# The own tiles 0 and 1 of a latent projection taken by halves, their loads on ScalarE's queue, in an eight-core attention layer

## The chip, the cores and the metric

One Trainium2 chip. The program runs on 8 cores, each with its own 256 query tokens (4 chunks of 64) and all 2048 tokens as keys, and there is no traffic between them. The metric is the device time in microseconds of the slowest core, median of several runs.

## What is computed

One layer of a streaming encoder with two attention groups that read the same normalised input. The part that the change touches is the latent projection of group A: each core computes `ckv` (128 columns) and `kr` (64 columns) for all tokens.

```python
u = rms_norm(h, pre_norm[i])
z = u @ w_in[i]
cq, ckv, kr, g_mla, q_s, k_s, v_s, g_swa = [z[..., bounds[t]:bounds[t + 1]] for t in range(len(SPLIT_SIZES))]
o_mla = mla_attention(cq, ckv, kr, mla_q_norm[i], mla_w_uq[i], mla_kv_norm[i], mla_w_ukv[i]) * jax.nn.silu(g_mla)
o_swa = swa_attention(q_s, k_s, v_s, swa_sinks[i], rel_bias) * jax.nn.silu(g_swa)
y = jnp.concatenate([o_mla, o_swa], axis=-1) @ w_out[i]
h = h + rms_norm(y, post_norm[i])
e = rms_norm(p[i] @ ple_proj[i], ple_norm[i])
h = h + jax.nn.sigmoid(h @ ple_gate[i]) * e
```

## The kernel before, in words

The 2048 tokens are 16 tiles of 128 (`lat 0` to `lat 15`). The first four (`SLOTS = 4`) hold the core's own chunks; they stand in `xs_raw`, the other twelve go through a ring of six in `x_raw`. A tile is [128 features, 8 feature blocks k, 128 tokens] in f32, 512 KB. Its latent product is a sum over the eight k: x as the stationary operand, the latent weights as the moving one (192 columns), into one PSUM bank.

The latent weights `w_lat_raw` (8 blocks of k, 768 KB) come in four parts of two blocks. ScalarE multiplies each block by the norm's gain in place (`lat_gain`, eight instructions), and `lat_gained` counts the blocks. Tiles come in two forms. A *whole* tile (`lat_whole`, the list `WHOLE`) multiplies f32 by f32. A *split* tile (`lat`) takes x and the weights as a high and a low part: ScalarE makes the high parts (`x_high`, `lat_high`), VectorE the low parts (`x_low`, `lat_low`). The trace counts two records to a matmul of a whole tile, so 16 to a tile, and 16 to a split tile too.

Beside the product, the squares of the own tiles are summed over the features: ScalarE squares a tile (`x_square`), VectorE adds the eight blocks in three steps (`sum_x`, lines 1086 to 1090) and TensorE adds over the partitions (`sum`, line 1454). From the four sums come the own tokens' rstd, turned by TensorE in `rstd_turn` (line 1509), and from it the normalised own input u in four parts (`u_scale`, `u_high`, `u_low`).

TensorE's order is written out by hand in `STEPS`: lat 0 to 3, bias, sum 0 to 3, lat 4, lat 5, rstd_turn, lat 6 to 13 and then the query projection `cq` with the rest. The orders of ScalarE, VectorE, GpSimd and SP come from `agenda`: it walks through that plan with assumed durations, gives every part a time (`add(time, part)`), and sorts. So a time in `agenda` only places an instruction among its engine's others; it runs in that order, and each engine waits in order for its semaphores.

Loads: SP's queue issues the four parts of `w_lat` with `gain` (4 KB) behind the first (lines 690 to 693), then own tiles 1 to 3, the identity, six tiles of `x_raw`, and later everything of the agenda. ScalarE's queue issues own tile 0 in two halves (lines 1047 and 1048), with the semaphores `first_here` and `own_here[0]`. Then ScalarE loads its table, scales the weights and goes through its agenda. TensorE starts with nine matmuls on ones (`WARM_UP`), waits in `lat_whole(0)` for the first half of tile 0, for each scaled block, and at k = 4 for the second half; a later tile waits for all of itself.

Of the kernel before, what the change touches and what calls it, by code (L numbers as in the profile page):

```python
# [32 lines left out]
KT = D // P  # L33
# [6 lines left out]
SLOTS = S // CH // CORES  # L40
# [27 lines left out]
WHOLE = (0, 1, 2, 3, 4, 6, 8, 10)  # L68
# [117 lines left out]
def agenda(banks):  # L186
# [89 lines left out]
    for half in range(2):  # L276
        add(start["lat", 3] + half, "lat_high", half)
        add(start["lat", 3] + 1 + half, "lat_low", half)
# [100 lines left out]
def layer(nc, a):  # L379
    with ExitStack() as ctx:  # L380
# [115 lines left out]
        first_here = sem("first_here")  # L496
# [130 lines left out]
        def _(sp):  # L627
# [62 lines left out]
            for j in range(KT // 2):  # L690
                sp.dma_start(w_lat_raw[:, 2 * j:2 * j + 2, :], a["w_lat"][:, 2 * j:2 * j + 2, :]).then_inc(lat_here[j], 16)
                if j == 0:
                    sp.dma_start(gain[:, :], a["gain"]).then_inc(gain_here, 16)
            for n in range(1, SLOTS):
                load_x(n)
# [113 lines left out]
        def _(act):  # L809
# [50 lines left out]
            def x_square(n):  # L860
                act.wait_ge(*x_arrived(n))
                if n == 0:
                    act.wait_ge(first_here, 16)
                if n >= SQ_SLOTS:
                    act.wait_ge(x_summed, n - SQ_SLOTS + 1)
                nc.scalar.activation(x_sq[:, n % SQ_SLOTS], x_tile(n), ACT.Square, scale=D ** -0.5).then_inc(x_squared, 1)  # L866
# [180 lines left out]
            act.dma_start(x_tile(0)[:, 0:KT // 2], a["xt"][0][:, 0:KT // 2]).then_inc(first_here, 16)  # L1047
            act.dma_start(x_tile(0)[:, KT // 2:KT], a["xt"][0][:, KT // 2:KT]).then_inc(own_here[0], 16)
# [350 lines left out]
        def _(pe):  # L1399
# [21 lines left out]

            def lat_whole(n):
                begin(("lat", n))
                if n == 0:
                    pe.wait_ge(first_here, 16)
                for k in range(KT):
                    if n == 0:
                        pe.wait_ge(lat_gained, k + 1)
                    if n or k == KT // 2:
                        pe.wait_ge(*x_arrived(n))  # L1430
                    ins = nc.tensor.matmul(banks["lat", n][:, 0:LAT], x_tile(n)[:, k, :], w_lat_raw[:, k, :], start=(k == 0),  # L1431
                                           stop=(k == KT - 1))
# [222 lines left out]
            run({**projections, "bias": bias_by_distance, "lat": lambda n: lat_whole(n) if n in WHOLE else lat(n), "rstd_turn": rstd_turn,  # L1655
# [110 lines left out]
```

## Time and profile before

| | |
|---|---|
| median of 3 runs | 237.81 us (237.27 to 240.1) |
| profiled execution, its own time | 238.21 us |
| its span (first to last instruction, slowest core, core 7) | 236.2 us |
| spans of the cores | 232.1 to 236.2 us |
| TensorE busy on core 7 | 223.4 us, 95% |
| VectorE, ScalarE, GpSimd busy | 73%, 66%, 19% |
| DMA | 40.20 MB in the span |

The profile is one execution of the program, shown for its slowest core unless a core is named. Times are from the start of the span. PE is TensorE (PEld its weight loads), DVE VectorE, ACT ScalarE, POOL GpSimd, SP the engine that issues most DMAs; a q behind the name is the engine's issuing queue. An arrow in brackets names what ended an engine's idle time. L and a number is the line of the kernel; many high and low parts and copies share a helper's line (811, 1068), so the tile names tell them apart. PEclk is the granted TensorE clock as a share of 2.4 GHz, and 0.5 is 1.2 GHz.

### The profile page before, as it was taken

The page shows a single profiled execution, that of the slowest core. Times are in us where ns is not written, and L with a number is a line of the kernel's source. Part 1 is how long each engine was busy: PE and PEld are TensorE (multiplying, and loading weights), DVE is VectorE, ACT ScalarE, POOL GpSimd, SP SyncE. Part 2 cuts the span into 40 slices and gives each one's busy share as a digit, 9 for nine tenths or more (in the row PEclk, how much of TensorE's full clock was granted, in tenths as well). Part 3 has the DMA queues.
Part 4 walks back from the last instruction along what each step waited for, and adds up shares of the span by engine and source line. Part 5 has one row for each costly group of instructions (what it writes and reads, how often), then busy time and mean ns, then how long its engine had stood idle before and what let it go on. Part 6 is the DMA issues. An engine that isn't in the chain of part 4 may idle for free.

```text
span 236.2 us, 3989 instructions; the slowest of 8 cores (232.1 to 236.2 us)
## 1 busy us (share of the span) xinstructions
PE 223.4 (95%) x1432; PEld 204.8 (87%) x1432; DVE 173.0 (73%) x289; ACT 156.5 (66%) x339; POOL 45.2 (19%) x76
## 2 busy tenths in 40 slices
PE   7699999999999959999988999999999999999993
PEld 6699999999989959999977889898888988888883
DVE  0083699855796776879999996886767778799345
ACT  2666777857877895999856784856867463567021
POOL 5000100000119155449370000000000004150000
PEclk9799999999999988999999999999999999999999
DMA  6999879986399999653004900001470378580013
GB/s 116 290 303 316 190 228 308 309 261 211 130 248 262 282 303 302 246 190 114 3 0 112 361 19 3 0 0 46 134 268 0 103 258 266 109 329 8 0 66 112
DMA packets 13651, 40.20 MB, mean 170 GB/s; under 512 B 1928, under 2 KB 3880, under 8 KB 13628
## 3 DMA queue, kind: packets, MB, share of 16 engines
q1 hardware_dynamic: 12624, 38.87, 53.5%
q10 hardware_dynamic: 816, 0.92, 1.4%
q0 software_dynamic: 192, 0.16, 0.4%
q8 instruction: 11, 0.18, 0.3%
q14 instruction: 8, 0.07, 0.1%
HBM read 38.50 MB, written 1.44 MB: 169 GB/s over the span
## 4 chain that ended last, share of the span: by engine, by line
PE 75%; DVE 10%; DMA 6%; ACT 5%; issue 3%; SPq 0%; DVEq 0%
PE bank L1407 16%; PE bank L1409 15%; PE bank L1408 15%; PE bank L1431 9%; PE bank L1444 8%; PE bank L1584 4%; DMA w_raw<-in_w_tiles 3%; DMA w_lat_raw<-in_w_lat 3%; DVE w_lo L1068 2%; PE bank L1509 2%; PE bank L1573 2%; PE bank L1572 2%; ACT w_hi L811 1%; DVE bank L1269 1%; DVE wt_lo L1068 1%
## 5 line engine op out<-in xcount | busy, mean ns | idle before, releaser
L1407 PE MATMUL bank<-u_hi,w_hi 128*128 128x256 f32 (+1 forms) x128 | 39.2, 306 | 3.3 <-DVE w_lo L1068 3.3
L1408 PE MATMUL bank<-u_lo,w_hi 128*128 128x256 f32 (+1 forms) x128 | 38.6, 301 | 0.0
L1409 PE MATMUL bank<-u_hi,w_lo 128*128 128x256 f32 (+1 forms) x128 | 38.5, 301 | 0.0
L811 ACT ACTIVATE w_hi<-w_raw 128x1024 fp32r<-128x1024 f32 x26 | 27.2, 1053 | 3.3 <-DMA w_raw<-in_w_tiles 3.3
L1407 PEld LDWEIGHTS bank<-u_hi,w_hi 128*128 128x128 f32 x128 | 25.0, 195 | 4.6 <-DVE w_lo L1068 4.0
L1068 DVE TENSOR_TENSOR w_lo<-w_raw,w_hi 128x1024 fp32r<-128x1024 f32 x20 | 25.2, 1268 | 3.1 <-ACT w_hi L811 2.9
L1409 PEld LDWEIGHTS bank<-u_hi,w_lo 128*128 128x128 f32 x128 | 25.1, 196 | 0.6
L1408 PEld LDWEIGHTS bank<-u_lo,w_hi 128*128 128x128 f32 x128 | 25.1, 196 | 0.6
L1444 PE MATMUL bank<-w_lat,x_hi 128*128 128x384 f32 x64 | 19.6, 367 | 0.2 <-issue 0.2
L811 ACT ACTIVATE wt_hi<-bank 128x512 fp32r<-128x512 f32 x18 | 10.6, 596 | 11.6 <-PE bank L1584 11.5
L1068 DVE TENSOR_TENSOR wt_lo<-bank,wt_hi 128x512 fp32r<-128x512 f32 x18 | 12.4, 689 | 5.6 <-ACT wt_hi L811 5.2
L1291 DVE TENSOR_REDUCE chunk_max<-bank 128x1 f32<-128x512 f32 x20 | 13.7, 684 | 3.0 <-PE bank L1573 2.9
L1431 PE MATMUL bank<-w_lat_raw,xs_raw 128*128 128x192 f32 x64 | 12.4, 359 | 2.7 <-ACT w_lat_raw L811 2.7
L1444 PE MATMUL bank<-w_lat,x_lo 128*128 128x192 f32 x64 | 15.0, 254 | 0.0
L1431 PEld LDWEIGHTS bank<-w_lat_raw,xs_raw 128*128 128x128 f32 x64 | 11.8, 212 | 3.3 <-DMA xs_raw<-in_xt 2.8
L811 ACT ACTIVATE x_hi<-x_raw 128x1024 fp32r<-128x1024 f32 x8 | 8.4, 1056 | 6.5 <-DMA x_raw<-in_xt 6.4
L1444 PEld LDWEIGHTS bank<-w_lat,x_hi 128*128 128x128 f32 x64 | 11.9, 188 | 0.4 <-issue 0.4
L1444 PEld LDWEIGHTS bank<-w_lat,x_lo 128*128 128x128 f32 x64 | 12.1, 191 | 0.0
L1086 DVE TENSOR_TENSOR x_sq<-x_sq 128x512 f32<-128x512 f32 x4 | 2.8, 688 | 12.2 <-ACT x_sq L866 12.2
L1407 PE MATMUL bank<-w_hi,mix_hi 128*128 128x512 f32 x28 | 11.3, 404 | 0.0
L1431 PE MATMUL bank<-w_lat_raw,x_raw 128*128 128x192 f32 x64 | 11.1, 327 | 0.0
L777 POOL COPY inv_wide<-row_inv 128x256 f32<-128x256 f32 x4 | 1.6, 399 | 49.4 <-DVE row_inv L1315 49.4
(260 smaller groups left out, 673.2 us busy)
## 6 DMA issues: line engine op xcount, KB each, us to landing
w_raw<-in_w_tiles SPq DMA_DIRECT2D x29, 512.0 KB, 5.9
x_raw<-in_xt SPq DMA_DIRECT2D x12, 512.0 KB, 11.4
rows<-in_x_rows SPq DMA_DIRECT2D x6, 512.0 KB, 7.7
rows_more<-in_x_rows SPq DMA_DIRECT2D x6, 512.0 KB, 7.2
xs_raw<-in_xt SPq DMA_DIRECT2D x3, 512.0 KB, 9.7
w_more_raw<-in_w_tiles SPq DMA_DIRECT2D x3, 512.0 KB, 4.5
w_spare_raw<-in_w_tiles SPq DMA_DIRECT2D x2, 512.0 KB, 4.5
x_own<-in_x_own SPq DMA_DIRECT2D x1, 1024.0 KB, 7.3
```

Of the source, the lines that this page charges most:

```text
L811: nc.scalar.activation(out, src, ACT.Copy, scale=scale).then_inc(done, 1)
L1068: nc.vector.tensor_tensor(out, src, f32(hi), ALU.subtract).then_inc(done, 1)
L1291: nc.vector.tensor_reduce(chunk_max[:, n, b:b + 1], banks[step][:, :], AX.X, ALU.max).then_inc(masked_max, 1)
L1407: nc.tensor.matmul(out, w_h, v_h, start=(first and i == 0), stop=False)
L1408: nc.tensor.matmul(out, w_h, v_l, start=False, stop=False)
L1409: ins = nc.tensor.matmul(out, w_l, v_h, start=False, stop=(last and i == len(triples) - 1))
L1431: ins = nc.tensor.matmul(banks["lat", n][:, 0:LAT], x_tile(n)[:, k, :], w_lat_raw[:, k, :], start=(k == 0), stop=(k == KT - 1))
L1444: ins = nc.tensor.matmul(out[:, 0:width], x, w_lat[:, k, 0:width], start=(k == 0 and width > LAT), stop=(k == KT - 1 and width > LAT))
L1509: ins = nc.tensor.transpose(banks[item][0:rows_out, n * P:(n + 1) * P], src, ident[:, :])
L1572: nc.tensor.matmul(out, q_r, k_rot[:, at], start=False, stop=False)
L1573: nc.tensor.matmul(out, q_m[0:ROPE + SLOTS], k_rot_lo[0:ROPE + SLOTS, at], start=False, stop=True)\
L1584: ins = nc.tensor.transpose(banks[item][:, i * P:(i + 1) * P], probs[:, r, kt * P:(kt + 1) * P], ident[:, :])
```

## The change

Tiles 0 and 1 are computed together: the first four blocks of k of tile 0, the first four of tile 1, then the last four of tile 0 and of tile 1, in the new function `lat_first_two`, which `lat 0` of the plan calls; `lat 1` does nothing. Own tile 1 is loaded by halves as tile 0 was, on ScalarE's queue, and gain goes ahead of all four halves there. SP's queue loses gain and tile 1. The list of whole tiles has 5, 7 and 9 in place of 6, 8 and 10. The high and low parts of the latent weights get earlier times in the agenda.

```diff
-WHOLE = (0, 1, 2, 3, 4, 6, 8, 10)
+WHOLE = (0, 1, 2, 3, 4, 5, 7, 9)
...
     for half in range(2):
-        add(start["lat", 3] + half, "lat_high", half)
-        add(start["lat", 3] + 1 + half, "lat_low", half)
+        add(start["lat", 2] + 1.85 + 0.15 * half, "lat_high", half)
+        add(start["lat", 3] - 0.4 + half, "lat_low", half)
...
-        first_here = sem("first_here")
+        first_here = [sem(f"first_here_{n}") for n in range(2)]
...
                 sp.dma_start(w_lat_raw[:, 2 * j:2 * j + 2, :], a["w_lat"][:, 2 * j:2 * j + 2, :]).then_inc(lat_here[j], 16)
-                if j == 0:
-                    sp.dma_start(gain[:, :], a["gain"]).then_inc(gain_here, 16)
-            for n in range(1, SLOTS):
+            for n in range(2, SLOTS):
                 load_x(n)
...
                 act.wait_ge(*x_arrived(n))
-                if n == 0:
-                    act.wait_ge(first_here, 16)
+                if n < 2:
+                    act.wait_ge(first_here[n], 16)
...
-            act.dma_start(x_tile(0)[:, 0:KT // 2], a["xt"][0][:, 0:KT // 2]).then_inc(first_here, 16)
-            act.dma_start(x_tile(0)[:, KT // 2:KT], a["xt"][0][:, KT // 2:KT]).then_inc(own_here[0], 16)
+            act.dma_start(gain[:, :], a["gain"]).then_inc(gain_here, 16)
+            for n in range(2):
+                act.dma_start(x_tile(n)[:, 0:KT // 2], a["xt"][n][:, 0:KT // 2]).then_inc(first_here[n], 16)
+            for n in range(2):
+                act.dma_start(x_tile(n)[:, KT // 2:KT], a["xt"][n][:, KT // 2:KT]).then_inc(own_here[n], 16)
...
+            def lat_first_two():
+                for half in range(2):
+                    for n in range(2):
+                        if half == 0:
+                            begin(("lat", n))
+                            pe.wait_ge(first_here[n], 16)
+                        else:
+                            pe.wait_ge(*x_arrived(n))
+                        for k in range(KT // 2 * half, KT // 2 * (half + 1)):
+                            if n == 0:
+                                pe.wait_ge(lat_gained, k + 1)
+                            ins = nc.tensor.matmul(banks["lat", n][:, 0:LAT], x_tile(n)[:, k, :], w_lat_raw[:, k, :], start=(k == 0),
+                                                   stop=(k == KT - 1))
+                        if half:
+                            ins.then_inc(banks.full_sem(("lat", n)), 1)
+
             def lat_whole(n):
                 begin(("lat", n))
-                if n == 0:
-                    pe.wait_ge(first_here, 16)
+                pe.wait_ge(*x_arrived(n))
                 for k in range(KT):
-                    if n == 0:
-                        pe.wait_ge(lat_gained, k + 1)
-                    if n or k == KT // 2:
-                        pe.wait_ge(*x_arrived(n))
                     ins = nc.tensor.matmul(banks["lat", n][:, 0:LAT], x_tile(n)[:, k, :], w_lat_raw[:, k, :], start=(k == 0),
```

What stands where, on the three engines at the opening. TensorE from its first instruction, before (bank n is that of tile n, then bias and sums):

```order
L1653 MATMUL bank0<-ones 128x128 x9
L1431 MATMUL bank0<-w_lat_raw,xs_raw 128x192 x8
L1431 MATMUL bank1<-w_lat_raw,xs_raw 128x192 x8
L1431 MATMUL bank2<-w_lat_raw,xs_raw 128x192 x8
L1431 MATMUL bank3<-w_lat_raw,xs_raw 128x192 x8
L1419 MATMUL bank5<-onehot,rel 128x192
L1454 MATMUL bank6<-ones,x_sum 128x1 x4
L1431 MATMUL bank4<-w_lat_raw,x_raw 128x192 x8
```

And the same place of TensorE with the change (line 1434 is in `lat_first_two`, 1443 in `lat_whole`):

```order
L1665 MATMUL bank0<-ones 128x128 x9
L1434 MATMUL bank0<-w_lat_raw,xs_raw 128x192 x4
L1434 MATMUL bank1<-w_lat_raw,xs_raw 128x192 x4
L1434 MATMUL bank0<-w_lat_raw,xs_raw 128x192 x4
L1434 MATMUL bank1<-w_lat_raw,xs_raw 128x192 x4
L1443 MATMUL bank2<-w_lat_raw,xs_raw 128x192 x8
L1443 MATMUL bank3<-w_lat_raw,xs_raw 128x192 x8
L1420 MATMUL bank5<-onehot,rel 128x192
L1466 MATMUL bank6<-ones,x_sum 128x1 x4
L1443 MATMUL bank4<-w_lat_raw,x_raw 128x192 x8
L1443 MATMUL bank0<-w_lat_raw,x_raw 128x192 x8
L1521 MATMUL bank5<-ident,rstd_wide 128x128 x4
```

The first half of tile 1 (bank 1) moved ahead of the second half of tile 0, and tile 5 is now a whole tile ahead of the turn of rstd.

ScalarE from its second square on, before (`x_sq` is a square of an own tile, `latent` and `lat_low` the copy and the square of a finished latent tile, `w_lat` a high part of the weights):

```order
L866 ACTIVATE x_sq<-xs_raw 128x1024 x2
L811 ACTIVATE latent<-bank0 128x192
L866 ACTIVATE x_sq<-xs_raw 128x1024
L857 ACTIVATE lat_low,mean_c<-latent 128x128
L811 ACTIVATE latent<-bank1 128x192
L866 ACTIVATE x_sq<-xs_raw 128x1024
L811 ACTIVATE x_hi<-x_raw 128x1024
L811 ACTIVATE w_lat<-w_lat_raw 128x4x192
L857 ACTIVATE lat_low,mean_c<-latent 128x128
L811 ACTIVATE latent<-bank2 128x192
L811 ACTIVATE w_lat<-w_lat_raw 128x4x192
```

And ScalarE at the same place with the change:

```order
L864 ACTIVATE x_sq<-xs_raw 128x1024 x2
L809 ACTIVATE latent<-bank0 128x192
L864 ACTIVATE x_sq<-xs_raw 128x1024
L855 ACTIVATE lat_low,mean_c<-latent 128x128
L809 ACTIVATE latent<-bank1 128x192
L809 ACTIVATE w_lat<-w_lat_raw 128x4x192
L864 ACTIVATE x_sq<-xs_raw 128x1024
L809 ACTIVATE w_lat<-w_lat_raw 128x4x192
```

One high part of the weights moved ahead of the last own square and the other right behind it; the high part of a split tile, `x_hi`, left this place.

VectorE with the change, from the tree of own tile 2 on (three rows of `x_sq` and `x_sum` are one tree; before, the two `w_lat` stood behind the last tree):

```order
L1087 TENSOR_TENSOR x_sq<-x_sq 128x512
L1089 TENSOR_TENSOR x_sq<-x_sq 128x256
L1091 TENSOR_TENSOR x_sum<-x_sq 128x128
L1069 TENSOR_TENSOR w_lat<-w_lat_raw,w_lat 128x4x192 x2
L1087 TENSOR_TENSOR x_sq<-x_sq 128x512
L1089 TENSOR_TENSOR x_sq<-x_sq 128x256
L1091 TENSOR_TENSOR x_sum<-x_sq 128x128
L1096 TENSOR_SCALAR mean_x_eps<-bank6 128x4
```

Both low parts of the weights now stand between the tree of tile 2 and that of tile 3.

## Rows read from the trace of the kernel before

**Rows 1.** The page's busy time of each engine, share of span, instructions

```profile
PE 223.4 (95%) x1432; PEld 204.8 (87%) x1432; DVE 173.0 (73%) x289; ACT 156.5 (66%) x339; POOL 45.2 (19%) x76
```

**Rows 2.** Chain that ended last, core 7, to 60 us: start, us, what, records

```profile
8.79 11.56 PE bank L1431 x60
20.35 0.52 PE bank L1419 x2
20.86 0.98 PE bank L1454 x8
...
27.67 2.60 PE bank L1431 x16
...
40.06 6.94 PE bank L1444 x48
```

**Rows 3.** Timeline, core 7, ScalarE then VectorE: start, us, instruction [idle before, releaser]

```profile
1.67 1.28 ACT L1050 ACT_TABLE_LOAD   x1 [1.67 <-PEq L1756]
7.11 0.80 ACT L811 ACTIVATE w_lat_raw<-w_lat_raw,gain 128x192 f32<-128x192 f32 x2 [3.94 <-DMA gain<-in_gain]
...
12.18 1.06 ACT L866 ACTIVATE x_sq<-xs_raw 128x1024 f32<-128x1024 f32 x1 [0.26 <-DMA xs_raw<-in_xt]
...
13.52 1.06 ACT L866 ACTIVATE x_sq<-xs_raw 128x1024 f32<-128x1024 f32 x1
...
15.19 0.33 ACT L811 ACTIVATE latent<-bank 128x192 f32<-128x192 f32 x1 [0.31 <-PE bank L1431]
...
20.41 0.83 ACT L811 ACTIVATE w_lat<-w_lat_raw 128x768 fp32r<-128x768 f32 x1
...
16.49 0.69 DVE L1086 TENSOR_TENSOR x_sq<-x_sq 128x512 f32<-128x512 f32 x1 [0.29 <-ACT x_sq L866]
...
17.68 0.29 DVE L1090 TENSOR_TENSOR x_sum<-x_sq 128x128 f32<-128x128 f32 x1
21.27 0.96 DVE L1068 TENSOR_TENSOR w_lat<-w_lat_raw,w_lat 128x768 fp32r<-128x768 f32 x1 [3.30 <-ACT w_lat L811]
...
40.19 2.35 DVE L1068 TENSOR_TENSOR x_lo<-x_raw,x_hi 128x1024 fp32r<-128x1024 f32 x2
```

**Rows 4.** Timeline, core 7, SP's issues: start, us, DMA, count

```profile
1.65 1.38 SPq L691 DMA_DIRECT2D w_lat_raw<-in_w_lat  x3
3.08 1.64 SPq L631 DMA_DIRECT2D xs_raw<-in_xt  x3
```

**Rows 5.** DMA issues, core 7: gain, x0's second half, last w_lat, x1, x2; us to landing

```profile
gain<-in_gain SPq DMA_DIRECT2D x1, 4.0 KB, 5.9
...
xs_raw<-in_xt ACTq DMA_DIRECT2D x1, 256.0 KB, 6.4
...
w_lat_raw<-in_w_lat SPq DMA_DIRECT2D x1, 192.0 KB, 7.4
...
xs_raw<-in_xt SPq DMA_DIRECT2D x1, 512.0 KB, 9.1
...
xs_raw<-in_xt SPq DMA_DIRECT2D x1, 512.0 KB, 9.7
```

**Rows 6.** Stretches, core 7 then 1: us; PE, PEld, DVE, ACT, POOL busy; PEclk; DMA; GB/s

```profile
8.70:12.00 3.30, 3.21 (x10) 3.16 (x11) 0.05 (x1) 2.83 (x7) 0.00 (x0) 0.51 0.99 316
...
12.00:16.00 4.00, 4.00 (x17) 4.00 (x16) 3.79 (x9) 2.62 (x5) 0.00 (x0) 0.62 1.02 316
```

**Rows 7.** Chain that ended last, core 4 (two rows), then core 1

```profile
3.08 7.96 DMA xs_raw<-in_xt
...
11.09 8.07 PE bank L1431 x48
...
9.16 12.90 PE bank L1431 x60
```

**Rows 8.** Waits in the whole span, core 7, TensorE then SP: us, times, longest

```profile
PE bank L1407 <- DVE w_lo L1068: 3.3, 3, 2.5
...
SPq L653 <- PE bank L1409: 87.6, 22, 10.2
```

More of the change, by code:

```diff
@@ L1654, in _ @@
             projections = {kind: lambda m, kind=kind: project(kind, m) for kind in ("cq", "k", "v", "qs", "gs", "gm")}
-            run({**projections, "bias": bias_by_distance, "lat": lambda n: lat_whole(n) if n in WHOLE else lat(n), "rstd_turn": rstd_turn,
+            run({**projections, "bias": bias_by_distance, "lat": lambda n: lat_first_two() if n == 0 else lat_whole(n) if n in WHOLE[2:] else lat(n) if n in SPLIT else None, "rstd_turn": rstd_turn,
                  "sum": sum_row, "cq_sum": query_squares,
```

## The prediction

> **What bounds the kernel now.** I read four views, in this order. First the busy shares: TensorE works 95% of the span [rows 1], so a change can only win where TensorE stands still or runs slowly, and it can lose wherever it makes TensorE wait. Second the chain of work that ended last, cut to the first 60 us on core 7, the slowest core: from 8.79 us it is TensorE all the way, tile after tile [rows 2]. The four own tiles end at 20.35, then come the bias product (0.52), the four sums (0.98), and latent tiles of 2.60 (whole, line 1431) or 2.31 (split, line 1444: three in 6.94) without a gap. So what happens before 20.35 moves everything behind it. Third, what happens before 20.35: the timeline of ScalarE [rows 3], the DMA issues with their time to landing [rows 5], and the granted clock [rows 6]. Fourth, the same stretch of other cores [rows 7].
>
> What the reader is to see there. Four whole tiles are 64 records in the trace, 16 to a tile, so 10.4 us at 2.60 each. On core 4 the last three run without a stop once x1 has landed: issue at 3.08, landing 7.96 later, and 48 records in 8.07 us, which is 3 x 2.60 plus a tail of 0.27 [rows 7]. On core 7, x1 lands at 3.08 + 9.1 = 12.2 [rows 4, 5], ScalarE's square of it starts at 12.18 [rows 3], and 12.2 + 8.07 = 20.3 is where the own tiles end. So on both cores the landing of x1 sets the end of the stretch. Tile 0 lies before it and is paced by the weights: gain lands at 7.11, and the last quarter of w_lat at about 2.6 + 7.4 = 10.0 [rows 3 to 5]. The low clock (1.2 GHz, the page's 0.5) held core 7 from 8.7 to 12.0, where the mean is 0.51 [rows 6], and was gone when x1 came. It was not gone on core 1: there 60 records took 12.90 against 11.56 on core 7 [rows 2, 7].
>
> **The change, part by part.** *Tile 1 by halves.* Before, three tiles stand behind x1's landing. Now the first half of tile 1 is done ahead of it, and 1.30 + 2 x 2.60 + 0.27 = 6.77 stand behind the landing of x1's second half. That is 1.30 less, if this half lands when x1 lands now.
>
> *Which it does not quite.* Bytes queued: by x1's landing at 12.2, both queues have moved w_lat (768 KB), gain, x0 (512) and x1 (512), 1796 KB. With the change x1 runs on ScalarE's queue while x2 already runs on SP's. If SP's queue were idle, x1's second half would land with the same bytes, at 12.2. If the two queues alternate row by row, its 2 KB rows go with x2's 4 KB rows and it lands with x2, at 3.6 + 9.7 = 13.3 [rows 4, 5]. The trace shows that the shares are not equal in bytes: by the time gain landed (7.11 [rows 3], so issued at 7.1 - 5.9 = 1.2) SP's queue had brought 196 KB, while x0's second half, the second issue of ScalarE's queue at the same time, completed that queue's 512 KB at about 1.2 + 6.4 = 7.6 [rows 5]. That is nearer to row by row, so I take 12.9, a loss of 0.7, with 0.0 and 1.1 as ends.
>
> The Trainium skill, "DMA: Bandwidth & Descriptors", section "Issuing engines are not separate DMA queues", says that transfers started by different engines run on the same 16 DMA engines and interleave, so that a second issuing queue saves only the issue time; its section "Queues, rings and completion order" has each engine take turns between queues by packets. By that rule alone x1's second half would come with x2 at 13.3 and the net would be 0.2. The landings of gain and x0 agree with taking turns; the size of a turn no row here shows.
>
> *The last weights.* They now share the engines with 1024 KB on ScalarE's queue instead of 512. The last quarter lands when SP's queue has moved 768 KB. If ScalarE's has moved as much, that is 1536 KB in all; with 2 KB rows against 1.5 KB rows it is up to 1796. Now 1284 KB are done at 10.0 and 1796 at 12.2, so it lands between 11.1 and 12.2. Behind it stand two scalings (0.40 each from start to start) [rows 3], the last product of tile 0, the half of tile 1 and two tiles: 0.85 + 0.3 + 1.30 + 5.20 + 0.27 = 7.9, so the own tiles would end between 19.0 and 20.1. By x1's second half at 12.9 they end at 12.9 + 6.77 = 19.7. The two paths are about equal; I take 19.7, against 20.35 now: **0.65 earlier**, with 0.2 and 1.4 as ends (13.3 and 12.2 plus 6.77).
>
> *gain first on ScalarE's queue.* It stops holding up SP's queue and starts the scaling earlier than 7.11, but x0's first half now goes behind it. Both move the start of tile 0, which is not on the path that sets the end. Priced at nothing; the cover is x1. Five issues instead of two hold ScalarE some 1.4 us longer (three issues took 1.38 on SP [rows 4]), and the table load of 1.28 [rows 3] moves from 1.67 to about 3.0 and ends at 4.3. ScalarE's next work waits for gain, now until 7.11, so gain may land 2.8 sooner before the load shows; without that cover it would cost up to 1.3. SP issues x2 and what follows about 1 earlier; its queue then holds more than the engines have brought, so nothing comes of it.
>
> *Whole tiles 5, 7, 9 for 6, 8, 10.* Eight whole and eight split tiles remain, so TensorE's work stays the same. Split tiles 5, 7, 9 become 6, 8, 10: each needs its high part on ScalarE and low part on VectorE, and VectorE's order around the u parts shifts by one tile. Six split tiles stand in a row at the end instead of five. Today low parts 12 and 13 take 2.35 from 40.19 [rows 3], so part 12 is ready near 41.4, and tile 12 starts at 40.06 + 2.31 = 42.4 [rows 2]: 1.0 to spare. From the turn of rstd to there, VectorE gets one more low part (1.18) and TensorE one whole tile fewer ahead of it and one split tile more, 0.3 less; but the low part that moved up, that of tile 6, is made before the turn, so about as much is to spare, less the 0.3. I price it at nothing, with 0.5 of loss as the end. The turn itself has two whole tiles as cover instead of a whole and a split one, 0.3 more.
>
> *Latent weight parts sooner.* This is the place to watch. On VectorE, both low parts of w_lat now stand ahead of the sum for tile 3, and the second waits for a ScalarE part that stands behind the square of x3. From x1's landing: square and copy 1.34 (12.18 to 13.52), next square, square of the latent and copy 1.36 + 0.33 = 1.69 without its 0.31 of waiting, w_lat 0.83, square of x3 1.06, w_lat 0.83, then on VectorE 0.96 and the tree of 1.48 (16.49 to 17.97) [rows 3]: together 8.2. TensorE asks for that sum at 6.77 + 0.52 + 0.75 = 8.04 after the same landing. So they meet; the wait is 0 to 0.5, and I take 0, because neighbouring instructions overlap by about 0.1. Behind this sum on TensorE stand tile 4 and all that follows, so any wait there counts in full.
>
> *Later.* Core 7 waits another 2.5 us in one piece for a low weight part. The loads of this ring wait for TensorE to free a slot (22 waits of SP) [rows 8], so they move with TensorE, and a gain at 20 us should pass.
>
> The sum: 0.65 off the profiled execution's own 238.21 us gives 237.56. The median of the three runs is 0.40 lower than that execution, so the forecast against the median is **237.2**.
>
> **The rivals.** *The gain is not there* (237.8). Either x1's second half lands with x2 (13.3, 0.2 gained) and the sum of tile 3 takes the rest, or the late weight swallows it. For it: the slowest core is the one with the 2.5 us wait for a weight [rows 8]. Against: that load starts when TensorE frees a slot, and everything between 20.35 and there moves with TensorE.
>
> *A larger gain* (235.9). On a core like core 1 the low clock cost time beyond x1's landing: 12.90 - 11.56 = 1.3 more than on core 7 [rows 2, 7]. If products spread over two tiles keep the clock up, such cores gain 0.65 + 1.3. For it: gain no longer delays the start. Against: the four half tiles stand apart by landings, so TensorE is still idle for about half of 7 to 13 us, and the slowest core here did not have this loss.
>
> *Slower through the clock* (238.5). On core 1 the low clock held on until about 15: the mean from 12 to 16 is 0.62 [rows 6], so about 3.0 of these 4 us at half. If more cores do that after the change, 12.9 to 15.0 at half rate costs 1.05, and the own tiles end at 20.75 instead of 20.35 (238.2); if it holds until 16, at 21.25 (238.7). It decides when the clock comes back later than 14.2 (0.65 of gain is 1.3 us at half rate). The Trainium skill, "TensorE: Matmul & The Clock Gate", Part 1, says that the throttled clock is the default and that activity releases it; pauses between half tiles would then be the danger. The trace agrees that it fell after the wait for gain and came back in unbroken work.
>
> **How the numbers follow.** Chances: forecast (236.5 to 237.6) 0.50; no gain (237.6 to 238.1) 0.23; larger gain (235.0 to 236.5) 0.13; slower through the clock (238.1 to 239.5) 0.14. The range 235.6 to 238.8 leaves out about half of the two outer cases. Two per cent is 4.8 us, about what a measurement of this kernel can tell from no change. The products, the bias and the sums ahead of tile 4 are 11.9 us of work that can't begin much before 7 and end at 21.85 now, so at most about 3 is to be won: faster by over 2% has 0.01, slower 0.02 and within it 0.97.
>
> **What would show it.** Right: the own tiles end near 19.7 on a core like 7; the last three pieces run 6.77 after x1's second half; the last w_lat quarter lands after 11; no wait of TensorE at the sums. Wrong: that half lands after 13.6, TensorE waits for VectorE's tree before tile 4, the clock stays at half beyond 14.2, or a low part of tiles 10 to 13 is waited for.

## The result, and the profile after

| | before | after |
|---|---|---|
| median of 10 runs each, us | 238.53 | 240.52 |
| ratio after to before | | 1.0099 [1.0069, 1.0129] |
| profiled execution, its span, us | 238.21, 236.2 | 241.09, 239.3 |
| own tiles end (first bias product), mean of 8 cores | 20.4 | 22.3 |
| x0's second half lands, 8 cores | 5.5 to 7.6, mean 6.7 | 11.3 to 14.0, mean 12.5 |
| x1 lands (after: its second half) | 11.0 to 14.0, mean 11.9 | 14.3 to 16.0, mean 15.1 |

The forecast was 237.2, in a range of 235.6 to 238.8; the kernel became 1% slower. Runs in which the chip throttled one die are left out of every ratio and mean below. The slowest core of the profiled execution is now core 1. TensorE's work is what it was in [rows 1], in a longer span (the page of after, first part):

```profile
PE 223.4 (93%) x1432; PEld 204.2 (85%) x1432; DVE 172.8 (72%) x289; ACT 156.2 (65%) x339; POOL 45.3 (19%) x76
```

The chain of the changed kernel answers to [rows 2, 7]. The first five rows are core 1, the last three core 5 (start, us, what, records; L1434 is the half tiles, L1443 whole tiles, L1420 the bias product):

```profile
2.15 10.97 DMA xs_raw<-in_xt
13.16 4.72 PE bank L1434 x16
17.89 5.20 PE bank L1443 x32
23.09 0.52 PE bank L1420 x2
23.61 0.98 PE bank L1466 x8
...
2.64 13.21 DMA xs_raw<-in_xt
...
15.89 1.57 PE bank L1434 x8
17.46 5.20 PE bank L1443 x32
```

Core 5 waits for x1's second half (issued at 2.64), and behind it stand 1.57 + 5.20 = 6.77, as the forecast had it. So it is on cores 2, 3, 4 and 7 too. Core 1 waits last for x0's second half (issued at 2.15), and then runs its 16 records in 4.72. On cores 0, 1 and 6 the half tiles behind x0's second half take 4.6 to 5.2. Before, TensorE was never held by x0's second half.

The landings on core 1, from the DMA issues (size, us to landing). Issued at 0.76 (gain), 1.20 (x0's first half), 2.13 (last latent weights), 2.61 (x2), 2.63 (x1's second half) and 3.1 (x3); this answers to [rows 5]:

```profile
gain<-in_gain ACTq DMA_DIRECT2D x1, 4.0 KB, 3.5
xs_raw<-in_xt ACTq DMA_DIRECT2D x1, 256.0 KB, 5.1
w_lat_raw<-in_w_lat SPq DMA_DIRECT2D x1, 192.0 KB, 8.6
xs_raw<-in_xt SPq DMA_DIRECT2D x1, 512.0 KB, 11.1
xs_raw<-in_xt ACTq DMA_DIRECT2D x1, 256.0 KB, 12.5
xs_raw<-in_xt SPq DMA_DIRECT2D x1, 512.0 KB, 12.3
```

So x2 is there at 13.7, x1's second half at 15.2 and x3 at 15.4. On all eight cores the order of landing is the same, one from each queue in turn: four parts of the weights, x2 and x3 on SyncE's queue, and between them gain, x0's first half, x1's first half, x0's second half and x1's second half. TensorE's timeline on core 1 shows what that costs (in brackets the idle time before, and who ended it):

```profile
6.33 1.57 PE L1434 MATMUL bank<-w_lat_raw,xs_raw 128*128 128x192 f32 x8 [1.72 <-DMA xs_raw<-in_xt]
9.33 1.57 PE L1434 MATMUL bank<-w_lat_raw,xs_raw 128*128 128x192 f32 x8 [1.43 <-DMA xs_raw<-in_xt]
13.16 4.72 PE L1434 MATMUL bank<-w_lat_raw,xs_raw 128*128 128x192 f32 x16 [2.27 <-DMA xs_raw<-in_xt]
```

And two stretches of core 1 (columns as in [rows 6]): the granted clock is 1.00 in the first and at half, 0.51, in the second, behind the pauses.

```profile
4.00:10.00 6.00, 2.85 (x18) 2.37 (x17) 0.00 (x0) 2.90 (x8) 0.68 (x2) 1.00 0.97 210
...
14.00:17.00 3.00, 3.00 (x11) 2.51 (x10) 2.10 (x4) 2.00 (x4) 0.00 (x0) 0.51 1.02 295
```

The last number of a row is GB/s. Before, core 1 in the same 4 to 10 us:

```profile
4.00:10.00 6.00, 2.80 (x13) 2.35 (x13) 0.00 (x0) 2.15 (x6) 0.68 (x2) 0.85 1.02 242
```

With the DMA engines busy in both, 210 GB/s against 242 (on the mean of the cores 233 against 261). Whether the smaller rows are the reason is not shown, and little hangs on it: on the mean of the cores x2 lands when it did before (13.6), and x3 0.4 later (15.8 against 15.4). TensorE's waits, longest first, answer to [rows 8]:

```profile
PE bank L1434 <- DMA xs_raw<-in_xt: 5.4, 3, 2.3
PE bank L1408 <- DVE w_lo L1069: 3.7, 3, 3.0
```

The 3.0 us wait for a weight's low part was there before: 2.5 on core 7, and 3.0 on cores 1 and 5 now. Nothing waits at the sums: tile 4 follows the own tiles as before.

The loss is thus ahead of the bias product. On the mean of the cores x1's last bytes come 3.2 us later (15.1 against 11.9), the halves take 1.3 off what stands behind them, and the own tiles end 1.9 later (22.3 against 20.4), close to the 2.0 us between the medians. That they agree so well is partly chance: by the end of the last latent tile these executions are 1.4 apart (59.0 against 57.6), because some cores of the kernel before lose time at tile 5 (see the plan alone), and their spans are 1.8 apart.

### The profile page after: what moved, and what is told of

The parts are those of the page before. It is cut to its first block, busy times and chain, and to the rows that moved or that the text cites. A ratio compares the mean times of both kernels' runs of the same rounds, so it can differ in the third digit from the quotient of the medians.

```text
span 239.3 us, 3991 instructions; the slowest of 8 cores (233.4 to 239.3 us)
## 1 busy us (share of the span) xinstructions
PE 223.4 (93%) x1432; PEld 204.2 (85%) x1432; DVE 172.8 (72%) x289; ACT 156.2 (65%) x339; POOL 45.3 (19%) x76
## 4 chain that ended last, share of the span: by engine, by line
PE 73%; DVE 10%; DMA 8%; ACT 5%; issue 3%; ACTq 1%; DVEq 0%
PE bank L1408 16%; PE bank L1409 15%; PE bank L1410 15%; PE bank L1456 8%; PE bank L1443 7%; DMA xs_raw<-in_xt 5%; PE bank L1596 4%; DMA w_raw<-in_w_tiles 3%; PE bank L1434 2%; DVE w_lo L1069 2%; PE bank L1521 2%; PE bank L1585 2%; PE bank L1584 2%; ACT w_hi L809 1%; DVE bank L1270 1%
## 5 line engine op out<-in xcount | busy, mean ns | idle before, releaser
L1456 PE MATMUL bank<-w_lat,x_hi 128*128 128x384 f32 x64 | 19.3, 364 | 0.0
L809 ACT ACTIVATE wt_hi<-bank 128x512 fp32r<-128x512 f32 x18 | 10.6, 595 | 11.6 <-PE bank L1596 11.6
L1292 DVE TENSOR_REDUCE chunk_max<-bank 128x1 f32<-128x512 f32 x20 | 13.7, 684 | 3.0 <-PE bank L1585 2.9
L1087 DVE TENSOR_TENSOR x_sq<-x_sq 128x512 f32<-128x512 f32 x4 | 2.8, 688 | 14.8 <-ACT x_sq L864 14.8
L1434 PE MATMUL bank<-w_lat_raw,xs_raw 128*128 128x192 f32 x32 | 7.9, 401 | 5.4 <-DMA xs_raw<-in_xt 5.4
L1434 PEld LDWEIGHTS bank<-w_lat_raw,xs_raw 128*128 128x128 f32 x32 | 6.5, 232 | 6.7 <-DMA xs_raw<-in_xt 6.7
L1456 PEld LDWEIGHTS bank<-w_lat,x_lo 128*128 128x128 f32 x64 | 12.1, 191 | 0.0
L1456 PEld LDWEIGHTS bank<-w_lat,x_hi 128*128 128x128 f32 x64 | 11.8, 188 | 0.0
L1408 PE MATMUL bank<-w_hi,mix_hi 128*128 128x512 f32 x28 | 11.3, 404 | 0.0
L1409 PE MATMUL bank<-w_lo,mix_hi 128*128 128x512 f32 x28 | 11.0, 392 | 0.0
L1443 PE MATMUL bank<-w_lat_raw,x_raw 128*128 128x192 f32 x64 | 11.0, 327 | 0.0
L1410 PE MATMUL bank<-w_hi,mix_lo 128*128 128x512 f32 x28 | 11.0, 391 | 0.0
## 6 DMA issues: line engine op xcount, KB each, us to landing
x_raw<-in_xt SPq DMA_DIRECT2D x12, 512.0 KB, 12.7
xs_raw<-in_xt SPq DMA_DIRECT2D x2, 512.0 KB, 11.7
```

The costliest lines, as they stand in the source:

```text
L809: nc.scalar.activation(out, src, ACT.Copy, scale=scale).then_inc(done, 1)
L1292: nc.vector.tensor_reduce(chunk_max[:, n, b:b + 1], banks[step][:, :], AX.X, ALU.max).then_inc(masked_max, 1)
L1408: nc.tensor.matmul(out, w_h, v_h, start=(first and i == 0), stop=False)
L1409: nc.tensor.matmul(out, w_h, v_l, start=False, stop=False)
L1410: ins = nc.tensor.matmul(out, w_l, v_h, start=False, stop=(last and i == len(triples) - 1))
L1456: ins = nc.tensor.matmul(out[:, 0:width], x, w_lat[:, k, 0:width], start=(k == 0 and width > LAT), stop=(k == KT - 1 and width > LAT))
```

## The experiments

Theory 1: the halves on ScalarE's queue are late because the two queues share the DMA engines in turns, with loads among them that nobody needs yet. Theory 2: the low clock behind the new pauses costs it. Theory 3: the plan's edits cost it. "Mean span" is over the eight cores and the runs, and its difference is to the kernel before, run beside it. The last column is one execution each; in three kernels with the loads of before (before, plan alone, whole tiles alone) it goes from 19.9 to 20.5.

| kernel | ratio to before | mean span, difference, us | own tiles end, mean of 8 |
|---|---|---|---|
| after | 1.0099 [1.0069, 1.0129] | 235.89 | 22.3 |
| plan alone | 0.9944 [0.9903, 0.9986] | 233.13, -0.61 | 19.9 |
| tile 0 before tile 1 | 1.0143 [1.0049, 1.0237] | 236.74, +3.00 | 23.1 |
| x2 waits for x1 | 1.0069 [1.0024, 1.0115] | 234.43, +0.69 | 21.4 |
| x1 among the weights | (2 runs) | 233.69, -0.05 | 19.9 |
| clock kept | 1.0105 [1.0030, 1.0181] | 235.53, +1.76 | 21.8 |
| halves in x1's place | 0.9982 [0.9942, 1.0021] | 233.02, -0.75 | 19.8 |
| x1 whole, other queue | 1.0104 [1.0049, 1.0159] | 235.81, +2.04 | 22.7 |
| last half on SyncE's queue | 1.0007 [0.9967, 1.0047] | 233.25, -0.52 | 19.7 |
| whole tiles alone | (1 run) | 233.34, -0.13 | 20.5 |
| weight parts alone | (0 runs) | – | – |
| plan and more matmuls | 0.9973 [0.9930, 1.0016] | 233.58, +0.11 | 20.4 |
| x2 by halves | 0.9988 [0.9913, 1.0062] | 234.09, +0.62 | 20.9 |

**Plan alone.** The kernel before with `WHOLE` and the two times of the weight parts changed.

```diff
-WHOLE = (0, 1, 2, 3, 4, 6, 8, 10)
+WHOLE = (0, 1, 2, 3, 4, 5, 7, 9)
-        add(start["lat", 3] + half, "lat_high", half)
-        add(start["lat", 3] + 1 + half, "lat_low", half)
+        add(start["lat", 2] + 1.85 + 0.15 * half, "lat_high", half)
+        add(start["lat", 3] - 0.4 + half, "lat_low", half)
```

> The kernel before with the plan's edits alone: whole tiles 5, 7, 9 for 6, 8, 10 and the latent weight parts sooner; every load and the order of the first two tiles stay as before. Theory 1 (the loss is all in the landings of x0's and x1's halves, which share the DMA engines with the weight and x2 queue): ratio to before 0.998 to 1.002, own tiles end (first bias matmul) at 19 to 22 us as before, mean of the cores 20.5. Theory 3 (the plan's edits cost it): ratio 1.007 to 1.012, with new waits of TensorE behind the own tiles.

0.9944: theory 3 falls, and the plan is worth more than theory 1 gave it. From the first bias product to the end of the last latent tile it takes 36.66 to 36.76 us on every core. Before, it took 36.7 to 36.8 on cores whose own tiles ended at 20.4 or later, but 37.1 on core 7 (20.3) and 37.4, 37.6 and 38.2 on cores 3, 4 and 6, where they ended at 19.0 to 19.3. In the changed kernel it is 36.67 to 36.77, with no own tiles ending before 21.0. The timeline of before on core 6 shows why, VectorE and then TensorE:

```profile
23.12 1.22 DVE L1068 TENSOR_TENSOR x_lo<-x_raw,x_hi 128x1024 fp32r<-128x1024 f32 x1
...
24.44 0.41 PE L1444 MATMUL bank<-w_lat,x_hi 128*128 128x384 f32 x1 [1.18 <-issue]
```

Tile 5's low part ends at 24.34, behind the two low parts of the latent weights, and TensorE stood 1.18 us for it.

**Tile 0 before tile 1.** After, with the two loops of `lat_first_two` exchanged.

```diff
-                for half in range(2):
-                    for n in range(2):
+                for n in range(2):
+                    for half in range(2):
```

> The changed kernel with its loads and plan, but tile 0 computed wholly before tile 1 instead of half by half. Theory 1: the landings stay late (x0's second half at 11.3 to 14, x1's second half at 14.3 to 16), so tile 0 waits for its second half, and tile 1's first half (1.3 us at full clock) now lies behind it: own tiles end 22.5 to 24 us, ratio to before 1.009 to 1.016, that is the halves' order saves at most 1.3 us of a loss that the loads make. If the order of halves were itself what costs the time (a rival), this would be back at before: own tiles end 20.5, ratio 1.000.

As theory 1 had it. The chain on core 3, the last of its cores to end the own tiles:

```profile
2.15 11.12 DMA xs_raw<-in_xt
...
13.32 6.36 PE bank L1434 x24
```

Now three half tiles and two whole ones stand behind x0's second half. The order by halves gives some 0.8 us back (mean span 236.74 against 235.89, own tiles 23.1 against 22.3); the loads take it several times over.

**x2 waits for x1.** After, with SyncE held ahead of x2 until x1's second half is there.

```diff
+            sp.wait_ge(own_here[1], 16)
             for n in range(2, SLOTS):
                 load_x(n)
```

> The changed kernel, but SyncE issues x2 and everything behind it only when x1's second half has landed, so that ScalarE's queue shares the DMA engines with the latent weights alone. Theory 1 (turns with x2, x3 and the weights delay the halves): x0's second half lands at 8 to 10 us (11.3 to 14 in the changed kernel), x1's second half at 11 to 12.5 (14.3 to 16), the wait of TensorE then moves to x2, which is issued at about 12 and lands 15 to 16: own tiles end 20.5 to 22.5, ratio 1.000 to 1.010. Theory 2 (the halves are slow by their own queue, whatever else runs): x0's second half still after 11, x1's second half still after 14, and with x2 behind it at 17 to 18 own tiles end at 23 to 25, ratio 1.010 to 1.020.

With x2, x3 and what stands behind them away, x1's second half lands at 10.2 to 11.5, four us sooner: the direct proof of the sharing. x0's second half improves less (9.5 to 11.0; expected 8 to 10), since it still stands behind x1's first half and shares with the weights. Then x2 is late, as the chain on core 4 shows, and after that pause two tiles take 7.13 instead of 5.20:

```profile
2.64 8.73 DMA xs_raw<-in_xt
...
11.39 4.79 DMA xs_raw<-in_xt
...
16.22 7.13 PE bank L1444 x32
```

**x1 among the weights.** After, with x1's first half on SyncE's queue behind two weight parts and the second behind four.

```diff
             for j in range(KT // 2):
                 sp.dma_start(w_lat_raw[:, 2 * j:2 * j + 2, :], ...)
+                if j == 1:
+                    sp.dma_start(x_tile(1)[:, 0:KT // 2], ...)
+            sp.dma_start(x_tile(1)[:, KT // 2:KT], ...)
...
```

> The changed kernel, but x1's two halves stand on SyncE's queue again, the first behind two latent weight parts and the second behind four, ahead of x2; gain and x0 alone on ScalarE's queue; tiles 0 and 1 still by halves. Theory 1: x0's second half lands at 7.5 to 10 us, x1's second half at 11 to 13 as x1 did before, and tile 1's rest behind it is 1.3 us of its own and 5.2 of tiles 2 and 3: own tiles end 19 to 20.5 (mean of cores), ratio to before 0.993 to 1.001. Theory 2 (the low clock after the pauses is what costs it, and halves make more pauses): own tiles end 21.5 to 23 in spite of the earlier landings, ratio 1.004 to 1.010.

Own tiles at 19.9: theory 1, against theory 2. But the sums now wait. On core 0 the last weights come at 12.5, and behind them stand ScalarE's scaling and its squares: the last sum waits 0.47 there. On six of the eight cores tile 4 starts 2.0 to 2.1 behind the bias product instead of 1.4, and from the bias product to the end of the last latent tile it takes 37.4 to 39.5 there, against 36.7 on the other two. That takes back what the earlier own tiles gave.

**Clock kept.** After, with three, four and two matmuls on ones in TensorE's three pauses.

```diff
+                        for _ in range({(0, 1): 3, (1, 0): 4, (1, 1): 2}.get((half, n), 0)):
+                            nc.tensor.matmul(banks["lat", 2][:, 0:P], ones[:, :], ones[:, :], start=True, stop=True)
```

> The changed kernel with nine more matmuls on ones (some 0.43 us each at full clock): three ahead of TensorE's wait for x1's first half, four ahead of x0's second half, two ahead of x1's second half; they write a bank that tile 2 clears. They fill the pauses, so TensorE should not be found at half clock behind them. If the low clock behind the pauses is a large part of the loss: the 16 records behind x0's second half take 2.6 to 3 us on every core (4.6 to 5.2 on cores 0, 1 and 6 of the changed kernel), own tiles end at 20.9 to 22.8, mean 21.6 (22.3 there), mean span 0.5 to 0.8 us below the changed kernel's 235.9. If only the landings count: mean of own tiles' end within 0.3 of 22.3 and the mean span within 0.3 of 235.9, because x1's second half (14.3 to 16) ends the wait anyway.

Core 0, where 16 records behind x0's second half took 5.19:

```profile
10.94 1.05 PE L1427 MATMUL bank<-ones 128*128 128x128 f32 x8
11.85 1.57 PE L1436 MATMUL bank<-w_lat_raw,xs_raw 128*128 128x192 f32 x8
13.25 0.61 PE L1427 MATMUL bank<-ones 128*128 128x128 f32 x4
14.02 1.57 PE L1436 MATMUL bank<-w_lat_raw,xs_raw 128*128 128x192 f32 x8 [0.16 <-DMA xs_raw<-in_xt]
```

The slow stretch is gone, the half tiles behind x0's second half take 1.57 or less, and on seven cores x1's second half sets the end. Own tiles end 0.45 sooner and the mean span (three runs) is 0.36 lower, between the two expectations. So the low clock costs the changed kernel some 0.4 us. But it is no part of the loss, because the kernel before pays as much: its own tiles end 0.47 later on the mean than x1's landing plus 8.07, by cores 0, 1 and 2, and those of the changed kernel 0.43 later than the landing of x1's second half plus 6.77, by cores 0, 1 and 6. (The added matmuls are shorter than the expectation had them: three take 0.83, not 1.3.)

**Halves in x1's place.** Plan, gain first on ScalarE's queue, x1 by halves, both on SyncE's queue where x1 stood; tile 0 before tile 1.

```diff
+            sp.dma_start(x_tile(1)[:, 0:KT // 2], a["xt"][1][:, 0:KT // 2]).then_inc(first_here[1], 16)
+            sp.dma_start(x_tile(1)[:, KT // 2:KT], a["xt"][1][:, KT // 2:KT]).then_inc(own_here[1], 16)
             for n in range(2, SLOTS):
...
```

> The plan's edits, gain first on ScalarE's queue, and x1 by halves, but on SyncE's queue in the place where x1 stood (behind all latent weights, ahead of x2), tile 0 wholly ahead of tile 1. This is what the forecast counted on: x1's second half at the landing that x1 had (11 to 14 us), behind it 6.77 instead of 8.07 us. Theory 1: x0's second half lands at 6 to 8.5, own tiles end at 18 to 20.5, mean 18.9 to 19.4 (19.9 with the plan alone); ratio to before 0.989 to 0.996, mean span 0.4 to 1.0 below the 233.1 of the plan alone. Rival: ScalarE's scaling and squares, or the sums of the tiles, end last instead, and the halves bring nothing: mean span 233.1 within 0.2.

The rival's number was right, not its reason: 233.02 against 233.13 for the plan alone is no difference, but no sum is waited for (tile 4 starts 1.43 behind the bias product on every core). The chain on core 1 tells why:

```profile
2.61 8.88 DMA xs_raw<-in_xt
...
11.53 2.87 PE bank L1434 x16
```

TensorE waits for the *first* half of x1 there, with all of tile 1 still behind it. It lands at 10.6 to 12.1, mean 11.3, and the second some 0.9 later, while with the plan alone the whole of x1 came at 10.9 to 12.8, mean 11.7. The first half is 0.4 ahead of where the whole was, not 1.3 of work ahead, and on cores 0, 3 and 4 low clock in tile 0 sets the end instead.

**x1 whole, other queue.** Plan alone, with x1 whole moved to ScalarE's queue behind x0.

```diff
-            for n in range(1, SLOTS):
+            for n in range(2, SLOTS):
...
+            act.dma_start(x_tile(1), a["xt"][1]).then_inc(own_here[1], 16)
```

> The plan's edits alone with one load moved: x1, whole, on ScalarE's queue behind x0's second half instead of on SyncE's behind the latent weights; gain stays where it was. It tells the queue from the halves. Theory 1 (the queues take turns, so x1 comes in with x2 and x3): x1 lands at 13.5 to 16 instead of 11 to 14, x0's second half as before at 6 to 9; own tiles end at 21.5 to 24, ratio to before 1.004 to 1.012. If it were the rows' size of the halves (2 KB instead of 4 KB) that makes them slow: x1 lands as before and the ratio is 0.993 to 0.998.

The ratio was right and its reason wrong. On core 7 (x1 issued at 1.67, the last two weight parts at 2.13 and 2.6; the last row is from its chain):

```profile
xs_raw<-in_xt ACTq DMA_DIRECT2D x1, 512.0 KB, 10.3
w_lat_raw<-in_w_lat SPq DMA_DIRECT2D x1, 192.0 KB, 10.6
...
w_lat_raw<-in_w_lat SPq DMA_DIRECT2D x1, 192.0 KB, 10.4
...
12.31 12.86 PE bank L1432 x60
```

x1 did not land late but *early*, at 8.3 to 12.0, together with the second weight part (8.1 to 11.8) beside which it was queued; its 4 KB rows took the larger share, and the weights came late (the last part at 13.0 here, 9.8 with the plan alone). TensorE stood 3.87 us for the second part and its scaling, and then the clock was low (0.50 from 12 to 16, 0.74 from 16 to 20): 60 records took 12.86, where 3.75 tiles of 2.60 and the tail of 0.27 make 10.0. On every core the chain comes from a weight part, and by the same estimate the low clock behind that wait makes some 2 us on the mean, most of this loss. So moving a load to the second queue takes from whatever runs beside it on the first.

**Last half on SyncE's queue.** After, with one load moved: x1's second half behind the weights, ahead of x2.

```diff
+            sp.dma_start(x_tile(1)[:, KT // 2:KT], a["xt"][1][:, KT // 2:KT]).then_inc(own_here[1], 16)
             for n in range(2, SLOTS):
                 load_x(n)
...
-            for n in range(2):
-                act.dma_start(x_tile(n)[:, KT // 2:KT], a["xt"][n][:, KT // 2:KT]).then_inc(own_here[n], 16)
+            act.dma_start(x_tile(0)[:, KT // 2:KT], a["xt"][0][:, KT // 2:KT]).then_inc(own_here[0], 16)
```

> The changed kernel with one load moved: x1's second half on SyncE's queue behind the latent weights and ahead of x2; gain, x0's first half, x1's first half and x0's second half stay on ScalarE's queue. Theory 1: x2 then starts only behind what the first two tiles need; x0's second half lands at 9 to 11.5 (11.3 to 14 in the changed kernel), x1's second half at 11 to 12.5 (14.3 to 16), own tiles end at 18.5 to 21, mean 19.0 to 19.8, ratio to before 0.990 to 0.998. If what stands on SyncE's queue does not matter for ScalarE's halves (rival: they are slow by themselves): x0's second half still past 11.3 and ratio 1.004 to 1.010.

This one load returns the whole loss: own tiles end 2.6 us sooner than after. Core 7 is what the change was drawn for:

```profile
2.15 7.93 DMA xs_raw<-in_xt
...
10.12 2.87 PE bank L1434 x16
12.99 5.44 PE bank L1443 x32
```

x0's second half is at 10.1 to 12.8 and x1's at 11.3 to 14.0. The ratio, 1.0007, is above the expected range's upper end of 0.998, and it is no better than the plan alone: on cores 0 and 2 x0's second half is still at 12.7 and 12.8, and on cores 1, 4 and 6 the wait at the sums that the prediction put at 0 to 0.5 has come, with tile 4 0.2 to 0.3 late. Core 4, where it runs from the second low part of the weights through the tree of tile 3:

```profile
19.21 0.96 DVE w_lat L1069
...
21.61 0.38 PE bank L1466 x2
```

No place tried here for the halves of x1 gave more than the plan alone.

**Whole tiles alone, weight parts alone.** Each edit of the plan by itself.

```diff
-WHOLE = (0, 1, 2, 3, 4, 6, 8, 10)
+WHOLE = (0, 1, 2, 3, 4, 5, 7, 9)
```

> The kernel before with the list of whole tiles alone changed (5, 7, 9 for 6, 8, 10), so that the first split tile is 6 instead of 5; the latent weight parts stay where they were. With both plan edits the mean span was 233.13 against 233.74, and from the first bias matmul to the end of the last latent tile it took 36.65 to 36.75 on every core, where before it took 36.7 on cores whose own tiles end late and 37.4 to 38.2 on those that end at 19.0 to 19.4. If the later first split tile is what removes that floor: 36.6 to 36.9 on every core, mean span 233.0 to 233.4. If it is the sooner weight parts: still over 37.2 on cores whose own tiles end before 19.5, mean span 233.6 to 233.9.

> The kernel before with the sooner latent weight parts alone; tiles 6, 8 and 10 stay whole and the first split tile is 5. If the weight parts are what tile 5 waited for: bias to the end of the last latent tile 36.6 to 36.9 on every core, mean span 233.0 to 233.4. If the wait was for tile 5's own low part: still over 37.2 on cores whose own tiles end before 19.5, mean span 233.6 to 233.9. Sooner parts that come in the way of the own tiles' squares would show as a wait of TensorE for the sums (rival, slower): mean span over 234.

Bias to last latent tile: 36.66 to 36.95 with the whole tiles alone (36.67 and 36.66 on cores 4 and 2, whose own tiles end at 18.6 and 19.5), and 36.69 to 36.78 with the parts alone, read on cores 0 to 3, 6 and 7 (36.72 on core 1, which ends them at 18.8). Either edit alone removes the wait for tile 5. Which is worth more time these two don't say, with one run and none.

**Plan and more matmuls.** Plan alone, `WARM_UP` 11 for 9 and seven matmuls on ones in tile 0 and ahead of tile 1.

```diff
+                    for _ in range({(0, 4): 2, (0, 6): 2, (1, 0): 3}.get((n, k), 0)):
+                        nc.tensor.matmul(banks["lat", 2][:, 0:P], ones[:, :], ones[:, :], start=True, stop=True)
```

> The plan's edits alone, with nine more matmuls on ones in TensorE's pauses: two at the start, two each ahead of blocks 4 and 6 of tile 0, three ahead of tile 1. Loads and tiles as before. With the plan alone x1's landing plus 8.07 ended the own tiles on four cores (19.0 to 20.9), and on the other four records at half clock (12.65 for 64, 12.40 for 60, 10.81 for 56 instead of 8.07 for 48) ended them later than that landing did. If the low clock of the first 12 us costs those cores 0.5 to 2.2 us: own tiles end at x1's landing plus 8.07 on all cores, mean 19.1 to 19.5 instead of 19.9, mean span 232.4 to 232.9, ratio 0.991 to 0.995. If not (rival: the extra matmuls only delay tile 0): mean span 233.1 or above.

It gained nothing: the mean span is 0.11 above that of the kernel before beside it, and own tiles end at 20.4. Timeline, core 2:

```profile
8.50 1.58 PE L1433 MATMUL bank<-w_lat_raw,xs_raw 128*128 128x192 f32 x4 [0.55 <-ACT w_lat_raw L811]
9.87 1.06 PE L1428 MATMUL bank<-ones 128*128 128x128 f32 x4
10.73 1.45 PE L1433 MATMUL bank<-w_lat_raw,xs_raw 128*128 128x192 f32 x4
...
13.78 7.97 PE L1433 MATMUL bank<-w_lat_raw,xs_raw 128*128 128x192 f32 x48
```

The clock fell at the wait ahead of 8.50 all the same (four records 1.58, against 0.94 at full clock), and then the extra matmuls took 1.06 instead of 0.61. Tile 1 starts at 13.8, 2.2 after x1's landing at 11.6.

**x2 by halves.** After, with x2 and x3 as two transfers each on SyncE's queue.

```diff
...
             for n in range(2, SLOTS):
-                load_x(n)
+                for half in range(2):
+                    at = slice(KT // 2 * half, KT // 2 * (half + 1))
+                    sp.dma_start(x_tile(n)[:, at], a["xt"][n][:, at]).then_inc(own_here[n], 16)
```

> The changed kernel with x2 and x3 on SyncE's queue also in halves (rows of 2 KB instead of 4 KB, four issues instead of two). If the two queues take turns by packets, ScalarE's halves get half of the DMA engines' time beside x2 instead of a third: x1's second half lands 0.7 to 2 us sooner (13.2 to 14.8 instead of 14.3 to 16), mean span 0.5 to 1.3 below the changed kernel's 235.9. If the share goes by bytes, or by whole transfers: x1's second half still at 14.3 to 16, mean span within 0.3 of 235.9 or above it, by the two issues and the smaller rows.

x1's second half lands at 13.1 to 15.3, mean 14.2 against 15.1 (15.1 and 14.8 in the clock kept and in tile 0 before tile 1, which have the same loads), and the mean span is 1.8 below after's (the kernel before was 0.3 faster beside it than in the other comparisons, so about 1.5). On core 4 (first half of x2 issued at 2.6, x1's second half at 2.63, second half of x2 at 3.1):

```profile
xs_raw<-in_xt SPq DMA_DIRECT2D x1, 256.0 KB, 9.8
xs_raw<-in_xt ACTq DMA_DIRECT2D x1, 256.0 KB, 11.2
xs_raw<-in_xt SPq DMA_DIRECT2D x1, 256.0 KB, 11.3
```

x1's second half still comes behind one transfer of the other queue, but that one is now half as large. Turns of whole transfers would bring that gain too, so this run does not tell them from turns of rows, as its expectation had thought.

## Why the prediction was wrong

**The step that failed** is the landing of x1's second half, "so I take 12.9, a loss of 0.7, with 0.0 and 1.1 as ends". On core 7 it landed at 2.63 + 12.01 = 14.6, 2.5 later than x1 had, and on the mean of the cores 3.2 later. I had seen that the queues take turns, but let the half land at the latest with x2 *as x2 landed before*. In the runs x2 goes first, at the time that it had before (13.6 on the mean), and x1's second half comes 1.5 behind it, 0.7 ahead of x3. With x2 held back it landed four us sooner, and ahead of x2 on the same queue 2.8 sooner, so the sharing with x2 and x3 is shown. Why ScalarE's queue runs behind x2, where equal turns would bring the two together, no run shows. The sum with the measured term has the right sign and size: +3.2 - 1.3 = +1.9; the low clock, 0.4 to 0.5 in both kernels, drops out of it.

**A step that was missing.** Under "gain first" I priced what moves tile 0 at nothing, "the cover is x1". The second half of x0 was moved from second to fourth place on its queue, behind gain and x1's first half, and landed 5.8 us later on the mean. On cores 0, 1 and 6 that cover was gone: they waited last for x0's half, not x1's. It took the low clock too: at full clock 8.07 behind x0's half would have ended their own tiles at 20.8, 21.2 and 22.1, ahead of what x1's half sets (21.6, 22.0 and 22.8); they ended at 23.1, 23.0 and 23.8.

**The rule that spoke against the change** had been read: the Trainium skill, "DMA: Bandwidth & Descriptors", section "Queues, rings and completion order", has each DMA engine go round its queues packet by packet. The runs agree: landings alternate between the queues, a 512 KB transfer lands with the 192 KB one beside it in the experiment on the other queue, and halving x2 brings the half of x1 forward by 0.9. I gave the rule's outcome too little, a gain of 0.2, by stopping at x2.

**The rivals.** Slower through the clock (238.5) had a true mechanism and the wrong weight: the clock did stay low beyond 14.2 (0.51 from 14 to 17 on core 1), but keeping it up gave back 0.36 of 2 us, about what the low clock had cost the kernel before. No rival held a landing after 13.3, so none reached 240.5; the text had named it only as a sign of being wrong ("after 13.6").

**What held.** Behind the last half stand 6.77, on the five cores where it sets the end. The sum of tile 3 is not waited for, though in two of the experiments with earlier landings it was (x1 among the weights, last half on SyncE's queue). The last weights land at 11.5 on core 7, within the 11.1 to 12.2 that I gave, and at 9.4 to 11.4 on the others. Scaling begins at once after the table load (4.53), so that load became the limit and cost nothing that counts. Whole tiles and weight parts were put at nothing each, and together gained 0.61 us: the prediction read core 7's tiles as "without a gap", where its chain has a wait ahead of tile 5:

```profile
24.56 0.15 issue
24.71 2.52 PE bank L1444 x16
```

Cores 3, 4 and 6, whose own tiles ended earlier, had the longer wait that any earlier end would have run into.

## What to carry to other kernels

Moving a load to an idle issuing queue does not put it ahead: it shares the DMA engines, turn by turn, with what the other queue holds, including loads that nobody needs yet, so count the transfers on both queues that are due before it. A load that sets the end belongs in one queue, in the order of need, ahead of the first load that can wait. And when a stretch is to end earlier, look in the trace at a core that already ends it early: what that core waits for next is the new floor.

## What the runs showed of the hardware

The share of a queue went by transfers of equal row count, not by bytes. Here every one of them counts 144 packets, gain's 4 KB too: the packets of ScalarE's queue rise by 432 for three more transfers (gain and two halves of 256 KB), those of SyncE's fall by 288 for two (gain and x1). From the third part of the page, first before, then after:

```profile
q1 hardware_dynamic: 12624, 38.87, 53.5%
q10 hardware_dynamic: 816, 0.92, 1.4%
```

```profile
q1 hardware_dynamic: 12336, 38.35, 52.5%
q10 hardware_dynamic: 1248, 1.45, 2.3%
```

So a 4 KB load ahead of the halves costs a place in the turns like a large one: with gain first on ScalarE's queue, where it no longer takes a turn of SyncE's queue but a weight part does (halves in x1's place), x0's second half landed at 8.6 to 9.6 instead of 5.5 to 7.6.

A turn is smaller than a whole transfer. With x1 whole on ScalarE's queue it landed only 0.17 to 0.21 behind the weight part beside it, on all eight cores. Had each DMA engine finished its share of the weight part before it began its 32 KB of x1, these would have taken some 1.4 us more; this is an estimate from the highest rate of a slice of that page, 370 GB/s, a sixteenth of it to an engine. Whether a turn is one row is not shown.

Matmuls put into pauses can cost as well as help. With the plan alone, on core 2, two of them came after the clock had fallen, took 1.06 instead of 0.61 and stood ahead of the tile's own work. In the changed kernel the first three took 1.1 to 1.5 instead of 0.83 on five cores, but they fitted into the pauses, and behind x0's second half every core was at full clock.
